# A fused decoder step on one core: the weight units of the experts are issued in another order, and the down weights by ScalarE on its own queue

### What does this kernel compute?

```python
def expert_ffn(xb, w1, b1, w2, b2):          # w1: 1024 x 2048, w2: 1024 x 1024, one pair per expert
    gu = xb @ w1 + b1
    gate, up = gu[:, :D_EXPERT], gu[:, D_EXPERT:]
    gate = jnp.minimum(gate, SWIGLU_LIMIT)
    up = jnp.clip(up, -SWIGLU_LIMIT, SWIGLU_LIMIT)
    glu = gate * jax.nn.sigmoid(gate * SWIGLU_ALPHA)
    return ((up + 1) * glu) @ w2 + b2

# moe: each token goes to its top 4 of 32 experts; the results, weighted by the softmax of the
# four logits, are added up per token. Then x + moe(...), and a final RMSNorm.
```

### What was edited?

Gate/up of expert e+1 now comes ahead of down of e, both in the order of buffers and on TensorE: the first gate/up product stands before the loop, and in step e TensorE transposes, gathers, adds two parts, multiplies gate/up of e+1 with two more adds in the middle of it, and then multiplies down of e. SyncE issues only gate/up units. ScalarE issues the down units of an expert, after it has copied that expert's gate/up result. The last turn of four experts is written out behind the loop (which runs `turns`, one less than `end`): there the down units of the last expert go to buffers that have no further gate/up unit, and the second is issued in two halves. The first units in the eight buffers are gate/up of experts 0 and 1. The diff, without the waits on `iters_ready` that now go to 2, the dropped credits of `gu_copied` and `t_done`, and the definition of the semaphore `last_landed`:

```diff
@@ -26,6 +26,7 @@
 SLOT = 2048
 UNITS = 6
 RING_UNITS = 8
+STEP_AT = [4, 10, 16, 22]
 ROWS_GU = 2
-        iters = sb("iters", [1, 1], I32)
+        iters = sb("iters", [1, 2], I32)
@@ -342,17 +348,13 @@
                     front_free(sp, n - RING)
                 sp.dma_start(ring[:, n % RING, :], front_dram[kind][c]).then_inc(landed[n % RING], 16)
 
-            def expert_unit(expert, number, i):
+            def gate_up(expert, number, u):
                 n = number % RING_UNITS
-                if i < 4:
-                    rows = w_gu[bass.ds(expert, 1), 2 * i:2 * i + 2].rearrange("a k p n -> (a k p) n")
-                    src = rows.rearrange("(p j) n -> p (j n)", j=ROWS_GU)
-                else:
-                    rows = w_dn[bass.ds(expert, 1), 4 * (i - 4):4 * (i - 4) + 4].rearrange("a k p n -> (a k p) n")
-                    src = rows.rearrange("(p j) n -> p (j n)", j=ROWS_DN)
+                rows = w_gu[bass.ds(expert, 1), 2 * u:2 * u + 2].rearrange("a k p n -> (a k p) n")
+                src = rows.rearrange("(p j) n -> p (j n)", j=ROWS_GU)
                 sp.dma_start(unit_buffer(n), src).then_inc(unit_landed[n], 16)
 
-            def first_unit(n):
+            def first_units(n):
                 if n == 0:
                     sp.wait_ge(grp, G["sS"] + 1)
@@ -362,38 +364,51 @@
                 else:
                     front_free(sp, NF - RING + 2 * (n - 2))
                     front_free(sp, NF - RING + 2 * (n - 2) + 1)
-                expert_unit(n // UNITS, n, n % UNITS)
-
-            def next_unit(e, expert, number, i):
-
-                if i == 0:
-                    sp.wait_ge(w_used, e * 4 - 4)
-                elif i == 1:
+                gate_up(n // 4, n, n % 4)
+
+            def unit_free(e, n):
+
+                if n == 0:
+                    sp.wait_ge(w_used, e * 4 - 1)
+                elif n == 1:
                     sp.wait_ge(d_done, e - 1)
-                elif i == 5:
-                    sp.wait_ge(gu_done, e)
                 else:
-                    sp.wait_ge(w_used, e * 4 - 5 + i)
-                expert_unit(expert, number, i)
+                    sp.wait_ge(w_used, e * 4 + n - 2)
+
+            def step(e, i, next_expert):
+
+                for n in range(4):
+                    unit_free(e, n)
+                    gate_up(next_expert, STEP_AT[i] + n, n)
 
             for n in range(RING_UNITS):
-                first_unit(n)
-            for n in range(RING_UNITS, 4 * UNITS):
-                next_unit(n // UNITS, n // UNITS, n, n % UNITS)
-
-            def four_experts(e, expert):
-                for n in range(4 * UNITS):
-                    next_unit(e + n // UNITS, expert + n // UNITS, n, n % UNITS)
-
-            with sp.Fori(1, NE // 4) as turn:
-                four_experts(turn * 4, turn * 4)
-
-            sp.wait_ge(iters_ready, 1)
+                first_units(n)
+            sp.wait_ge(w_used, 3)
+            gate_up(2, STEP_AT[1], 0)
+            sp.wait_ge(gu_done, 1)
+            gate_up(2, STEP_AT[1] + 1, 1)
+            for n in range(2, 4):
+                unit_free(1, n)
+                gate_up(2, STEP_AT[1] + n, n)
+            for e in range(2, 4):
+                step(e, e, e + 1)
+
+            with sp.Fori(1, NE // 4 - 1) as turn:
+                for i in range(4):
+                    step(turn * 4 + i, i, turn * 4 + i + 1)
+            for i in range(3):
+                step(NE - 4 + i, i, NE - 3 + i)
+
+            sp.wait_ge(iters_ready, 2)
             end = sp.value_load(iters[0:1, 0:1], min_val=8, max_val=40)
             with sp.If(end > 8):
                 with sp.Fori(1, end >> 3) as again:
-                    with sp.Fori(0, NE // 4) as turn:
-                        four_experts(again * NE + turn * 4, turn * 4)
+                    step(again * NE - 1, 3, 0)
+                    with sp.Fori(0, NE // 4 - 1) as turn:
+                        for i in range(4):
+                            step(again * NE + turn * 4 + i, i, turn * 4 + i + 1)
+                    for i in range(3):
+                        step(again * NE + NE - 4 + i, i, NE - 3 + i)
             for m, m_end in Y_PARTS:
                 sp.wait_ge(y_done, m_end)
@@ -562,16 +577,32 @@
             act.wait_ge(late_zero, 3)
             act.dma_start(y_hot[0:NE, 1, :], b_down).then_inc(bdn_in, 16)
 
-            act.wait_ge(iters_ready, 1)
+            act.wait_ge(iters_ready, 2)
             end = act.value_load(iters[0:1, 0:1], min_val=8, max_val=40)
+            turns = act.value_load(iters[0:1, 1:2], min_val=7, max_val=39)
             act.wait_ge(emptied, NG)
-            with act.Fori(0, end) as it:
+            def copy_gate_up():
+                nc.scalar.activation(gu_sb.rearrange("p (a b) -> p a b", a=2), ps[:, 0:2, :], ACT.Copy).then_inc(gu_copied, 1)
+
+            def down(expert, number, u):
+                n = number % RING_UNITS
+                act.dma_start(unit_buffer(n), down_rows(expert, u)).then_inc(unit_landed[n], 16)
+
+            def four_experts(it, final):
+
+                if not final:
+                    here, there = (it & 7) * 4, ((it + 1) & 7) * 4
                 for i in range(4):
                     e, pair, nxt = it * 4 + i, it * 2 + i // 2, 1 - i // 2
-                    act.wait_ge(gu_done, e + 1)
-                    act.wait_ge(t_done, e + 1)
-                    nc.scalar.activation(gu_sb.rearrange("p (a b) -> p a b", a=2), ps[:, 0:2, :],
-                                         ACT.Copy).then_inc(gu_copied, 1)
+                    if final and i == 2:
+                        act.wait_ge(w_used, e * 4 + 3)
+                        down(NE - 1, STEP_AT[3], 0)
+                        act.wait_ge(d_done, e)
+                        n = (STEP_AT[3] + 1) % RING_UNITS
+                        for part in range(2):
+                            act.dma_start(unit_buffer(n)[:, SLOT * part:SLOT * part + SLOT],
+                                          down_rows(NE - 1, 1)[:, SLOT * part:SLOT * part + SLOT]).then_inc(
+                                              last_landed if part else unit_landed[n], 16)
                     pos = pair * 3 + 2 * (i % 2)
                     if i % 2 == 0:
                         act.wait_ge(side_filled, pos + 2)
@@ -582,9 +613,28 @@
                     act.wait_ge(side_filled, pos + 2)
                     nc.scalar.activation(xg[nxt][:, 4 * (i % 2):4 * (i % 2) + 4, :], ps[:, 5, :].rearrange("p (a b) -> p a b", a=4),
                                          ACT.Copy).then_inc(side_copied, 1)
+                    if not (final and i == 3):
+                        act.wait_ge(gu_done, e + 2)
+                        act.wait_ge(t_done, e + 1)
+                        copy_gate_up()
+                        if not final:
+                            for u in range(2):
+                                down(there if i == 3 else here + i + 1, STEP_AT[(i + 1) % 4] + 4 + u, u)
+                        elif i < 2:
+                            for u in range(2):
+                                down(NE - 3 + i, STEP_AT[i + 1] + 4 + u, u)
                     act.wait_ge(d_done, e + 1)
                     row = SLOTS * (i % 2)
                     nc.scalar.activation(y_hot[row:row + 64, i // 2, 0:512], ps[0:64, 4, :], ACT.Copy).then_inc(y_left, 1)
+
+            act.wait_ge(gu_done, 1)
+            copy_gate_up()
+            for u in range(2):
+                down(0, STEP_AT[0] + 4 + u, u)
+            with act.Fori(0, turns) as it:
+                four_experts(it, False)
+            four_experts(turns, True)
+            nc.scalar.activation(warm[:], eps[:], ACT.Sqrt)
             for m in range(KT):
                 act.wait_ge(c_added, end * 16 + m + 2)
@@ -838,7 +888,8 @@
             dve.wait_ge(emptied, G["rank"] + 1)
             link(TTN(over, limits[:], cmax.to_broadcast([P, 4]), ALU.is_lt))
             link(nc.vector.tensor_reduce(nover, over, AX.X, ALU.add))
-            TS(iters[:], nover[0:1, :], 8.0, 8.0, ALU.mult, ALU.add).then_inc(iters_ready, 1)
+            TS(iters[:, 0:1], nover[0:1, :], 8.0, 8.0, ALU.mult, ALU.add).then_inc(iters_ready, 1)
+            TS(iters[:, 1:2], nover[0:1, :], 8.0, 7.0, ALU.mult, ALU.add).then_inc(iters_ready, 1)
             dve.wait_ge(ex_out, 1)
             link(TTN(ex[:], ex[:], gt[:], ALU.mult))
@@ -868,10 +919,7 @@
                         dve.wait_ge(side_filled, pair * 3 + 1)
                         dve.wait_ge(rank_cut, pair + 1)
                         build_p((pair + 1) & 15)
-                    dve.wait_ge(c_added, e * 4 + 1)
-                    for r in range(2):
-                        combine(e * 4 + r, 4 * (i % 2) + r)
-                    dve.wait_ge(t_done, e + 2)
+                    dve.wait_ge(t_done, e + 1)
                     turned = ps[:, 2:4, :].rearrange("p a (k h s) -> p (a k) h s", h=2, s=SLOTS)
                     both = tb.rearrange("p k (h s) -> p k h s", h=2)
```

(119 more changed lines are left out.)

### What does the profiler show before the change?

One profiled execution on the slowest core, in us unless ns is written; L12 is line 12 of the kernel. 1 busy time (PEld: TensorE's weight loads), 2 busy tenths in 40 slices (PEclk: granted clock), 3 DMA queues, 4 the chain that ended last, 5 costly groups with the idle time before them and its releaser, 6 DMA issues.

```text
span 1207.8 us, 15000 instructions
## 1 busy us (share of the span) xinstructions
PE 1146.7 (95%) x5983; PEld 618.0 (51%) x5983; DVE 300.8 (25%) x633; ACT 157.1 (13%) x243; POOL 28.1 (2%) x62
## 2 busy tenths in 40 slices
PE   8999999999999999999999999999999999999996
PEld 7888887685444444544444444344434443434444
DVE  5114532342212122222121221212121212121214
ACT  2011011031111101211010111011101110111012
POOL 0000000000000000000000000000000000000000
PEclk9999999999999999999999999999999999999999
DMA  9963344997999999999999999999999999999993
GB/s 366 393 232 139 118 156 142 427 381 284 420 428 428 429 428 428 430 427 429 429 427 429 430 427 430 428 428 429 428 429 429 428 428 429 428 428 430 428 427 123
DMA packets 38808, 458.25 MB, mean 379 GB/s; under 512 B 5856, under 2 KB 6624, under 8 KB 8064
## 3 DMA queue, kind: packets, MB, share of 16 engines
q1 hardware_dynamic: 35856, 454.11, 89.5%
q10 hardware_dynamic: 2928, 3.80, 0.9%
HBM read 454.41 MB, written 3.23 MB: 379 GB/s over the span
## 4 chain that ended last, share of the span: by engine, by line
PE 38%; DMA 31%; DVE 6%; issue 1%; DVEq 0%; ACT 0%; SPq 0%; ACTq 0%
PE ps L1186 21%; DMA ring<-in_w_gu 17%; DMA arena<-in_w_gu 14%; PE ps L1230 12%; DVE arena L880 2%; PE ps L1212 2%; PE ps L1161 2%; DVE arena L890 1%; DVE arena L893 1%; DVE arena L887 1%; PE ps L1135 0%; PE ps L1238 0%; DVE resid L908 0%; PE ps L1196 0%; DVEq L880 0%
## 5 line engine op out<-in xcount | busy, mean ns | idle before, releaser
L1186 PE MATMUL ps<-ring,arena 128*64 128x512 f32 x1536 | 341.2, 594 | 26.1 <-DMA ring<-in_w_gu 26.1
L1186 PEld LDWEIGHTS ps<-ring,arena 128*64 128x64 f32 x1536 | 109.3, 137 | 253.4 <-issue 206.1
L958 PE MATMUL ps<-arena,ring 128*128 128x264 f32 (+1 forms) x800 | 179.2, 386 | 1.4 <-issue 1.0
L1230 PE MATMUL ps<-ring,arena 128*64 128x512 f32 x768 | 170.1, 595 | 6.5 <-DVE arena L893 6.5
L859 DVE TENSOR_TENSOR resid<-resid,ps 128x264 f32<-128x264 f32 x128 | 50.1, 425 | 479.7 <-PE ps L1161 479.7
L958 PEld LDWEIGHTS ps<-arena,ring 128*128 128x128 f32 x800 | 151.6, 190 | 27.2 <-issue 1.6
L1186 PE MATMUL ps<-arena 128*64 128x512 f32 x512 | 114.0, 594 | 7.5 <-DMA arena<-in_w_gu 7.5
L1230 PEld LDWEIGHTS ps<-ring,arena 128*64 128x64 f32 x768 | 53.0, 137 | 112.4 <-issue 95.9
L1135 PE MATMUL ps<-arena 128*128 128x128 f32 x816 | 101.7, 281 | 0.0
L1135 PEld LDWEIGHTS ps<-arena 128*128 128x128 f32 x816 | 99.2, 197 | 0.0
L573 ACT ACTIVATE arena<-ps 128x1024 f32<-128x1024 f32 x32 | 32.8, 1024 | 452.8 <-PE ps L1186 452.8
(11 more groups left out here) (188 smaller groups left out, 499.6 us busy)
## 6 DMA issues: line engine op xcount, KB each, us to landing
ring<-in_w_gu SPq DMA_DIRECT2D x96, 2048.0 KB, 30.3
ring<-in_w_dn SPq DMA_DIRECT2D x48, 2048.0 KB, 35.3
arena<-in_w_gu SPq DMA_DIRECT2D x32, 2048.0 KB, 29.9
arena<-in_w_dn SPq DMA_DIRECT2D x16, 2048.0 KB, 35.3
ring<-in_w_in SPq DMA_DIRECT2D x10, 1024.0 KB, 27.8
ring<-in_kc SPq DMA_DIRECT2D x8, 1024.0 KB, 4.8
ring<-in_vc SPq DMA_DIRECT2D x8, 1024.0 KB, 5.0
ring<-in_w_v SPq DMA_DIRECT2D x4, 1024.0 KB, 23.1
```

The lines of the kernel that those rows point to most:

```text
L958: last = mm(b[:, 0:width], w[:, k, P * (m % 2):P * (m % 2) + P], source(k), start=(k == 0), stop=(k == KT - 1))
L1186: last = mm(ps[64 * h:64 * h + 64, n, :], xg[cur][:, k, SLOTS * (i % 2):SLOTS * (i % 2) + SLOTS], w[:, at:at + 512], start=(k == 0), stop= ...
L1230: last = mm(ps[64 * h:64 * h + 64, 4, :], hid[:, k, :], w[:, at:at + 512], start=(k == 0), stop=(k == KT - 1))
```

### What were the times without the change?

| what | value |
|---|---|
| time, median of 3 runs | 1209.21 us (1208.95 to 1210.45) |
| the profiled execution's own time | 1209.51 us |
| span in the profile | 1207.8 us |
| TensorE matmul (PE) busy | 1146.7 us, 95% |
| VectorE (DVE), ScalarE (ACT) busy | 300.8 us, 157.1 us |
| HBM read | 454.41 MB, 379 GB/s over the span |
| chain that ended last | PE 38%, DMA 31%, DVE 6% |
| in_w_gu units, issue to landing | 30 us; 128 units of 2048 KB |
| in_w_dn units, issue to landing | 35.3 us; 64 units of 2048 KB |

### What happened to the run time?

Run time went up by 1.2%.

The kernel after the change took 1222.84 us (median of 4 runs, 1221.17 to 1225.32). Against the runs of before beside it, it takes 1.0115 times as long (95% interval 1.0102 to 1.0128), 1.1 to 1.2% more; between the two medians (1209.21 us before) lie 13.6 us. One run of the kernel before at 4210.04 us stands among its four and is no part of the ratio. The profiled execution took 1221.73 us, with a span of 1220.0 us.

The account below looks back on a forecast made before the run. The prediction took the DMA engines to bound the kernel throughout. Start +6 us and end +8.6 us with shared queues made +15 us (+3 in issue order); with part made up, it forecast 1219 us, 8 in 10 between 1208.5 and 1227.

Parts of the forecast that it names:

- The loop is bound by the DMA engines, and the new order gains nothing in it: First to last expert: DMA engines full at 428 GB/s, 29.4 us per expert against TensorE's 28; reordering gives nothing.
- the case for a faster kernel: Whole kernel: two queues keep engines 0.8% fuller over 900 us, end gains 3 us: 1205 us; over 0.2% faster, chance 0.13.
- The start costs 6 us: Stream's restart: first issue waits for the third unit, 6.9 us later; about 1 us may come back: +6 us.
- two queues that share the engines put the last down product 18 us behind the stream, +8.6 us: Kernel's end: evenly shared engines land the last gate/up unit 5 us before stream end; product ends 18 us behind: +8.6 us.
- It is the last four down units, beside the last gate/up units, that do it.: Kernel's end: four down units of experts 30 and 31 take half the rate beside the last gate/up units.
- The late landing that the prediction named: Kernel's end: with two queues sharing, the last gate/up unit lands only 5 us before the stream ends.
- With transfers in order of issue the end would gain 3 us.: Kernel's end: last transposes and activation run while down units land; product ends 6 to 7 us behind the stream: -3 us.

### Why was the prediction right, and where it was not?

The main cause of the measured 13.6 us: the down weights on a queue of their own. They share the DMA engines with the gate/up units that are needed first, so these land late while the down units wait in their buffers. With all units back on one queue in the order of use, and the late start of the stream kept, the kernel took 1214.4 instead of 1222.8 us, 8.4 us less. The rest is that late start: with it undone as well, the kernel took 1209.3 us, 5.2 us less again, and was as fast as before (ratio 1.0002, 0.9992 to 1.0012). So, taken together, TensorE's new order, the last turn written out and the split last unit are worth nothing that can be measured.

- **The loop is bound by the DMA engines, and the new order gains nothing in it.** Right. Between 400 and 1100 us every kernel of this study moved 428 or 429 GB/s, with one queue or two. So the case for a faster kernel, that two queues keep the engines 0.8% fuller, has nothing in its favour.
- **The start costs 6 us**, because the ninth weight unit is issued when the third unit is used and no longer when the first is. Right. The stream ended 6.3 us later (1190.0 against 1183.7 us). Put alone into the kernel before, the late start cost 5.8 us; taken out of the one-queue kernel, it gave back 5.2. A stream that is full to its end gives back nothing of a late start.
- **At the end, two queues that share the engines put the last down product 18 us behind the stream, +8.6 us.** Right in kind, and 1.8 us too much: 16.4 us behind, against 9.6 before, +6.8. The prediction put the last gate/up unit 5 us ahead of the stream's end; it was seen to land 7.8 us ahead. The work behind it was forecast well, 23.4 us against 24.2. In the kernel before, a second queue alone cost 11.2 us.
- **It is the last four down units, beside the last gate/up units, that do it.** This step was not enough. With just those down units issued on the common queue the kernel took 1220.6 us, only 2.3 us less. TensorE was late before they came. With two queues it waits for the fourth gate/up unit of expert 30 until 1152.28 us and then still has both down units of expert 29 to do, 7.0 us, that had landed already; its transposes begin at 1164.28 us. With one queue they begin at 1156.13 us, since the down units themselves are what it waits for. Of the 8.15 us between them 7.0 are the down product and 1.5 a granted clock that was halved behind the wait (which itself ended 0.3 us earlier than with one queue). This lag costs nothing in the loop, because the DMA engines are full all the same. At the end it stands there whole: 24.2 us of work behind the last gate/up unit, against 17.3 us behind the last unit waited for with one queue. The late landing that the prediction named is real and lies on the chain that ended last, but the lag by itself already brings TensorE to that unit only some 0.3 us before it lands.
- **With transfers in order of issue the end would gain 3 us.** Wrong by those 3 us. With one queue in the order of use the down product ended 9.1 us behind the stream, against 9.6 before. The prediction does not write this sum out; with its other terms it would be 3.65 + 5.5 + 7.1 us of work less the 9.8 us that two units take of the stream, 6.5 us. Two terms of it are mis-sized. The transposes and the activation took 6.6 us (1180.44 to 1187.07 us with one queue and the early start), not 5.5. And the stream ended only some 8.3 us after the last unit waited for was seen to land, not 9.8, because the 16 engines don't finish a unit together, and it has landed only with its last part. Before, the stream's end works out at 1183.7 us, but 197 GB/s still moved between 1183 and 1184 us and 98 between 1184 and 1185 (DMA share 0.46 and 0.23), and the last unit, issued at 1150.39 us, landed 35.5 us later, at 1185.9. That this spread explains the whole difference is inferred. In both orders of TensorE two units stand behind the last one waited for, and 17.2 or 17.3 us of work; that is why the order brings nothing.
- **What the sum left out:** ScalarE's table for the square root. Its load of 1.28 us stood in the final chain before (at 1199.15 us); now it runs at 1207.04 us beside the last adds, and the kernel ends 13.6 us behind the last down product instead of 14.5. The sum of the measured parts is 6.3 + 6.8 - 0.9 = 12.2 us, the difference of the two profiled spans. The terms of the prediction add up to +15 us; its forecast of +10 had some of that taken off without a reason from the profile, and the measured 13.6 us between the medians lie between the two.

What stays open: how the remaining share of each queue depends on the moment of issue. With the start alone put back, the last gate/up unit landed 2.0 us earlier though the stream ended 4.3 us earlier, and the time fell by 3.5 us instead of the 5.2 that the start is worth with one queue. Also open is what the lag would cost if the clock had stayed up.

### What carries over to other kernels?

When the DMA engines are full, the order in which units land is the thing to protect. Here a second queue added no bandwidth (428 GB/s with it and without) and gave later work about half of the engines, so that units needed first came last. Keep one stream on one queue in the order of use, and if an engine must issue some of it, ask when those bytes are needed. Look for the price of a lag not in the loop, where a full stream hides it, but behind the last transfer, and count what stands behind the last unit waited for; and don't hold back the first refill after a rest, since a stream that is full to the end pays every microsecond of it.

### What did the runs show of the hardware?

- Of two down units issued by ScalarE right behind each other, the first landed some 14 us after its issue and the second some 23 us, 9.8 us apart, beside a SyncE queue whose units took 29 us. On one queue a down unit took 33 to 35 us. In the kernel before with only the second queue added, a pair took 13.9 and 23.3 us.
- With the stream full, one queue or two moved 428 to 429 GB/s on this one core. The engines did not stop together at its end: before, the DMA share was 0.85, 0.46 and 0.23 in the three stretches of 1 us from 1182 us on, and the last unit landed at 1185.9 us.
- With two queues TensorE's waits for DMA grew from at most 1.25 us at a time to 2.3 us in the loop, and behind some of them TensorE's granted clock fell from 2.4 to 1.2 GHz: the unit at 1152.28 us took 5.20 us instead of 3.65, at a granted clock of 0.5. Others didn't show it: a wait of 2.29 us at 682.46 us, and one of 3.50 us with the start put back, were followed by 3.65 us. With one queue, where no wait for weights in the loop was over 1.25 us, no gate/up or down unit was slowed. Two units behind waits in the timeline of the kernel after:

```profile
682.46 3.65 PE L1220 MATMUL ps<-ring,arena 128*64 128x512 f32 x16 [2.29 <-DMA ring<-in_w_gu]
...
741.18 5.35 PE L1220 MATMUL ps<-arena 128*64 128x512 f32 x16 [2.28 <-DMA arena<-in_w_gu]
```

  The granted clock (third from the right) in a stretch of it, 1152 to 1153 us:

```profile
1152.00:1153.00 1.00, 0.72 (x2) 0.30 (x4) 0.00 (x0) 0.00 (x0) 0.00 (x0) 0.51 1.08 459
```

  In the loop this cost nothing, as the stream sets the pace; with one queue for the last transfers alone it is 1.7 us of the path to the end (5.35 against 3.65 us).
